# Head sums one round sooner and latent values in the first query rounds

**Trace summary.** The page is one execution under the profiler, slowest core; times in us unless marked ns, Lnnn a source line. Parts: engine busy times, 40 slices in busy tenths (PEclk is TensorE's granted clock), DMA queues, the critical chain, the costliest instruction groups (busy, mean ns, idle before and its releaser), DMA issues.

```text
span 2015.3 us, 29593 instructions
## 1 busy us (share of the span) xinstructions
PE 1912.1 (95%) x11518; PEld 1604.6 (80%) x11518; DVE 1366.3 (68%) x2448; ACT 922.4 (46%) x1623; POOL 27.8 (1%) x56
## 2 busy tenths in 40 slices
PE   7999999999999999999999989999999989999987
PEld 3777456688888888887756888999999879999877
DVE  6665475688787887765567666665776755776764
ACT  3345465554433231354556655444444643544552
POOL 0000000000000000000000000000000000000000
PEclk9999999999999999999999999999999999999998
DMA  7331021255355555322131345454554325554323
GB/s 284 123 108 58 28 116 43 69 184 175 109 202 202 194 183 207 142 89 92 51 143 64 126 159 193 168 173 162 167 159 137 95 94 164 161 159 136 105 79 99
DMA packets 56473, 272.18 MB, mean 135 GB/s; under 512 B 6416, under 2 KB 7568, under 8 KB 39184
## 3 DMA queue, kind: packets, MB, share of 16 engines
q1 hardware_dynamic: 48848, 225.40, 32.7%
q0 software_dynamic: 7488, 44.90, 6.4%
HBM read 269.22 MB, written 1.05 MB: 134 GB/s over the span
## 4 chain that ended last, share of the span: by engine, by line
PE 73%; DVE 12%; ACT 8%; issue 5%; DMA 1%; SPq 0%; ACTq 0%; DVEq 0%
PE bank L563 18%; PE bank L565 17%; PE bank L564 17%; ACT w_parts L1409 3%; PE bank L906 2%; DVE small_lo L1928 2%; PE bank L914 2%; PE bank L599 2%; PE bank L715 2%; PE bank L1187 1%; PE bank L1188 1%; PE bank L1189 1%; PE bank L1003 1%; PE bank L610 1%; ACT small_hi L1407 1%
## 5 line engine op out<-in xcount | busy, mean ns | idle before, releaser
L563 PE MATMUL bank<-h_hi,small_hi 128*128 128x256 f32 (+3 forms) x992 | 312.5, 315 | 12.3 <-DVE small_lo L1928 6.2
L565 PE MATMUL bank<-h_hi,small_lo 128*128 128x256 f32 (+3 forms) x992 | 302.3, 305 | 0.0
L564 PE MATMUL bank<-h_lo,small_hi 128*128 128x256 f32 (+3 forms) x992 | 302.2, 305 | 0.0
L1928 DVE TENSOR_TENSOR small_lo<-ring,small_hi 128x1024 fp32r<-128x1024 f32 (+2 forms) x196 | 227.2, 1171 | 106.3 <-ACT small_hi L1407 104.6
L564 PE MATMUL bank<-h_parts,w_parts 128*128 128x256 f32 (+1 forms) x784 | 262.7, 335 | 0.0
L1931 DVE TENSOR_TENSOR w_parts<-ring,w_parts 128x2048 fp32r<-128x2048 f32 x87 | 199.3, 2291 | 90.0 <-ACT w_parts L1409 90.0
L1409 ACT ACTIVATE w_parts<-ring 128x2048 fp32r<-128x2048 f32 x86 | 164.0, 1907 | 174.4 <-PE bank L565 174.4
L563 PE MATMUL bank<-b_parts,w_parts 128*128 128x256 f32 (+1 forms) x656 | 218.8, 334 | 1.5 <-DVE w_parts L1931 1.1
L565 PE MATMUL bank<-b_parts,w_parts 128*128 128x256 f32 (+1 forms) x656 | 217.9, 332 | 0.0
L564 PE MATMUL bank<-b_parts,w_parts 128*128 128x256 f32 (+1 forms) x656 | 217.8, 332 | 0.0
L563 PEld LDWEIGHTS bank<-h_hi,small_hi 128*128 128x128 f32 (+2 forms) x992 | 188.3, 190 | 26.8 <-issue 13.9
(11 more groups left out here) (297 smaller groups left out, 3836.6 us busy)
## 6 DMA issues: line engine op xcount, KB each, us to landing
ring<-in_w SPq DMA_DIRECT2D x204, 512.0 KB, 3.5
ring<-in_w SPq DMA_DIRECT2D x96, 1024.0 KB, 4.8
lowrank<-in_rows POOLq DMA_DIRECT2D x24, 1024.0 KB, 5.2
prob<-in_rows POOLq DMA_DIRECT2D x24, 512.0 KB, 3.8
wide<-in_ada SPq DMA_DIRECT2D x8, 1024.0 KB, 9.9
ring<-in_w SPq DMA_DIRECT2D x16, 288.0 KB, 2.9
lowrank<-in_bias POOLq DMA_DIRECT2D x2, 2048.0 KB, 11.2
x<-in_x SPq DMA_DIRECT2D x2, 1024.0 KB, 9.9
```

The lines of the kernel that those rows point to most:

```text
L563: pe.matmul(ps, w[0][:, k, :], hi, start=k == 0, stop=False)
L564: pe.matmul(ps, w[0][:, k, :], lo, start=False, stop=False)
L565: return pe.matmul(ps, w[1][:, k, :], hi, start=False, stop=k == nk - 1)
L1928: dve.tensor_tensor(small_lo[:, slot, 0:size], small[:, slot, 0:size], small_hi[:, pair, 0:size].bitcast(F32), ALU.subtract).then_inc(*sig ...
```

**Timings so far.**

- median of 3: 2017.03 us (2014.93 to 2017.22)
- the profiled execution: its time: 2017.22 us
- its span: 2015.3 us
- TensorE matmul busy: 1912.1 us (95%)
- VectorE busy: 1366.3 us (68%)
- ScalarE busy: 922.4 us (46%)
- TensorE share of the chain that ended last: 73%
- mean granted TensorE clock: 0.986

**Computes.**

```python
def mixer_proj(h, w_in, g_qa, w_uq, g_kva, w_ukv, g_mq, g_mk, g_nq, g_nk):
    ...
    mq = (rms_norm(c_q, g_qa) @ w_uq).reshape(b_, s_, MLA_HEADS, MLA_QK)
    kv = (rms_norm(c_kv, g_kva) @ w_ukv).reshape(b_, s_, MLA_HEADS, MLA_NOPE + MLA_V)
    k_nope, mv = kv[..., :MLA_NOPE], kv[..., MLA_NOPE:]
    k_rope = jnp.broadcast_to(k_r[:, :, None, :], (b_, s_, MLA_HEADS, MLA_ROPE))
    mk = jnp.concatenate([k_nope, k_rope], axis=-1)
    mq = rms_norm(mq, g_mq)
    mk = rms_norm(mk, g_mk)
    ...
    nv = na[:, :, 2]
```

**Change tried.** In the key rounds, the head sum, the norm and the scaling of a head come one round behind its copy, not two. The four latent value products stand in query rounds 0 to 3, ahead of the head sum. The head sum and the norm of query 7 move from before attention into its first round, behind the first score; the rotations of queries 6 and 7 and the scaling of query 7 are done in rounds 0, 2 and 1 of attention. The load of `bias`, which overwrites the latent buffers, waits for the last query projection in place of the last latent value product.

```diff
--- before.py
+++ after.py
@@ -52,7 +52,6 @@
 GRID, KW, KH = 64, 16, 8
 NEG = -1e30
 AHEAD = 3
-VALUES_AT = (2, 4, 7)
 LINE = 128
 TURN_BANKS, VALUE_BANKS, GATE_BANKS = (0, 1, 2, 3, 4), (5,), (6, 7)
 FILL_FROM, FILL_STEPS = (34, 18), (4, 2)
@@ -843,25 +842,16 @@
                 project_heads("nk", 0)
                 pe.wait_ge(*event("kr_gain", l))
                 rotate(("krot", l), krope[NOPE:QK, 2, TC:TT], ("krot_sin", l))
-                for i in range(NH + 2):
+                for i in range(NH + 1):
                     if i < NH and i % 2 == 0:
                         ps = next_bank("mk", l, i // 2, until=("copied", "mk", l, i + 1))
                         mm = linear(ps[:, :], weights("uk", l, i // 2), lambda k: ckv[:, k, :], ("normed", "ckv", l))
                         full(mm, "mk", l, i // 2)
-                    if i > 1:
-                        head_sum("mk", i - 2, l, TT)
+                    if i:
+                        head_sum("mk", i - 1, l, TT)
 
                     if i < NH:
                         nv_tile(l, i // 4, i % 4)
-
-                def latent_values(t):
-
-                    w = weights("uv", l)
-                    ps = next_bank("mv", l, 0, t, until=("v_copied", "mv", l, 0, t))
-                    for k in range(2):
-                        mm = pe.matmul(ps[:, :], ckv[:, k, P * t:P * t + P], w[:, k, :], start=k == 0, stop=k == 1)
-                    full(mm, "mv", l, 0, t)
-
                 def turn_query(i):
 
                     pe.wait_ge(*event("normed", ("mq", i), l, 0))
@@ -876,21 +866,23 @@
                                 pe.wait_ge(*event("cq_lo", l, k))
                             mm = split_product(ps[0:QK, 0:cw], w, k, cq_hi[k][:, t0:TT], cq_lo[:, k, t0:TT], 6)
                         full(mm, "mq", l, i)
+                    if i < 4:
+                        w = weights("uv", l)
+                        ps = next_bank("mv", l, 0, i, until=("v_copied", "mv", l, 0, i))
+                        for k in range(2):
+                            mm = pe.matmul(ps[:, :], ckv[:, k, P * i:P * i + P], w[:, k, :], start=k == 0, stop=k == 1)
+                        full(mm, "mv", l, 0, i)
                     if i:
                         head_sum("mq", i - 1, l, cw)
                     if i > 1:
                         turn_query(i - 2)
-                    if i in VALUES_AT:
-                        latent_values(VALUES_AT.index(i))
-                head_sum("mq", NH - 1, l, cw)
 
                 def last_queries(u):
 
                     if u == 0:
-                        latent_values(3)
-                    if u == 1:
                         turn_query(NH - 2)
-                    if u == 4:
+                        head_sum("mq", NH - 1, l, cw)
+                    if u == 2:
                         turn_query(NH - 1)
 
                 def head_tiles(gname, qs, ks, vs, rows, qcol, nk):
@@ -1269,7 +1261,7 @@
         def _(pool):
             for l in range(L):
 
-                pool.wait_ge(*event("psum_full", "mv", l, 0, 3))
+                pool.wait_ge(*event("psum_full", "mq", l, NH - 1))
                 pool.dma_start(bias[:, :, :, :], dram["bias"][l]).then_inc(*signal("bias_in", l, by=16))
                 for b in range(ROWS, 48 if l == 0 else 0):
 
@@ -1572,31 +1564,26 @@
                     if i < NH:
                         act.wait_ge(*event("copied", "mk", l, i))
                         square(("mk", i), l, 0, 1, mk[0:NOPE, i, :], slice(0, NOPE), kr=i < 4)
-                    if i > 1:
-                        rms(("mk", i - 2), l, QK, QK, TT, ("k_ready", l, i - 2))
+                    if i:
+                        rms(("mk", i - 1), l, QK, QK, TT, ("k_ready", l, i - 1))
                     if i < NH:
                         j, t = divmod(i, 4)
                         copy_values("nv", l, j, t, nv[:, t, 256 * j:256 * j + 256], ("nv", l, j, t))
-                def latent_values(t):
-                    copy_values("mv", l, 0, t, mv[:, t, :], ("mv", l, 0, t))
-
                 for i in range(NH):
                     if i < NH - 2:
                         split_weights(("uq", l, i + 2), 1)
                     if i < NH:
                         act.wait_ge(*event("copied", "mq", l, i))
                         square(("mq", i), l, 0, 1, mq[0:QK, i, t0:TT], slice(0, QK))
+                    if i < 4:
+                        copy_values("mv", l, 0, i, mv[:, i, :], ("mv", l, 0, i))
                     if i:
                         rms(("mq", i - 1), l, QK, QK, cw, ("normed", ("mq", i - 1), l, 0))
-                    if i in VALUES_AT:
-                        latent_values(VALUES_AT.index(i))
-
-                rms(("mq", NH - 1), l, QK, QK, cw, ("normed", ("mq", NH - 1), l, 0))
 
                 def split_gate(g, u):
 
                     if g[0] == "mla" and u == 0:
-                        latent_values(3)
+                        rms(("mq", NH - 1), l, QK, QK, cw, ("normed", ("mq", NH - 1), l, 0))
                     if g[0] == "mla" and u in (4, 8):
                         split_half(place["g1", l, 0][0], u // 4 - 1)
                     for i, a in split_turn(l, tile_index(l, g, u)):
@@ -2260,8 +2247,8 @@
                         r = slice(NOPE * (i % 2), NOPE * (i % 2) + NOPE)
                         dve.wait_ge(*event("psum_full", "mk", l, i // 2))
                         dve.tensor_copy(mk[0:NOPE, i, :], bank(("mk", l, i // 2))[r, :]).then_inc(*signal("copied", "mk", l, i))
-                    if i > 1:
-                        v = i - 2
+                    if i:
+                        v = i - 1
                         dve.wait_ge(*event("rs", ("mk", v), l))
                         r = given("rs", (("mk", v), l))
                         dve.scalar_tensor_tensor(mk[0:NOPE, v, :], mk[0:NOPE, v, :], p("g_mla_k", l)[0:NOPE, :],
@@ -2299,12 +2286,8 @@
                     dve.tensor_copy(y_heads(y0 + pair)[:, qcol:qcol + T], bank((g, "Y", pair))[:, 0:T]).then_inc(*signal("y_copied", g, pair))
 
                 def with_tile(g, u):
-                    if (g[0], u) == ("mla", 1):
-                        rope_query(NH - 2)
-                    if (g[0], u) == ("mla", 2):
-                        scale_query(NH - 1)
-                    if (g[0], u) == ("mla", 4):
-                        rope_query(NH - 1)
+                    if g[0] == "mla" and u < 3:
+                        (lambda: rope_query(NH - 2), lambda: scale_query(NH - 1), lambda: rope_query(NH - 1))[u]()
                     i = tile_index(l, g, u)
                     first = 16 if l else 32
                     if i == first:
```

**After the run.** Slower: a run takes 0.64% more time than it did.

The changed kernel takes 2030.58 us (median of 5, 2027.37 to 2031.76), the kernel before 2017.03 us (median of 5, 2014.82 to 2018.72): ratio 1.0064 [1.0053, 1.0077]. It is slower by 0.64%.

The account below looks back on a forecast made before the run. TensorE was taken to set the pace, with only a few short stalls moved. Layer 0 keys +1.7, head of attention 0 and layer 1 -0.5 us sum to +1.2 us: 2018.2 us, between 2014.0 and 2022.5 us.

Parts of the forecast that it names:

- The head of attention in layer 0: Fourth value product's 1.6 us bank wait goes, query 6's rotation waits as long, query 7's sum sits behind: counted 0.
- Layer 1: Key and query rounds of layer 1: +0.8 for keys, -3.8 for the first query, +2.5 given back, together -0.5 us.
- the key stall: Layer 1 keys: the first head's sum waits for ScalarE's square, ending at 971.4 against 970.6 us, a loss of 0.8 us.
- the queries' last rounds and first scores: Layer 1: rounds 4 to 7, without value products, wait for the chain on the other two engines, giving back about 2.5 us.
- The -3.8 us for the first query's wait: Layer 1 queries: two latent value products ahead of the first query's sum remove its 2.1 us wait and similar clock loss.
- The keys in layer 0: Layer 0 key rounds: +3.1 stall, +1.7 clock behind it, -1.4 and -1.7 at the last key, together +1.7 us.
- The stall at the first head sum: Layer 0 keys: TensorE idles 3.1 us behind the first value tile until ScalarE's square of the first head ends.
- The clock loss behind it: Layer 0 keys: about 1.7 us behind the new 3.1 us stall, as much as behind the old 1.9 us wait.
- The last key's wait: Layer 0 keys: the 1.9 us wait for the last key's square shrinks to about half a microsecond; 1.7 us clock loss goes.

**Why the prediction was wrong.**

No change (+1.2 us, range 2014.0 to 2022.5 us) was forecast; the change cost 0.64%, 2030.58 us against 2017.03.

**The main cause: at the head of attention, the last queries' rotations and the last head sum take banks in which scores stand.** A turn of banks makes TensorE, which works in order, wait until the last user's reader is done, and that reader is an engine that works in order too. In layer 0 the rotation of query 6 takes the bank of the first score. VectorE must first wait for ScalarE's norm of query 6 (until 247.64 us), scale that query and rotate query 5 (until 249.6) before it reduces that score at 249.65, and ScalarE's exponential follows at 250.38, so TensorE stands still for 3.85 us. The next scores wait 0.83 us until ScalarE has read the sum of query 7 out of its bank, and the rotation of query 7 another 1.95 us for the exponential of a later score. In layer 1 it is the first score that waits, 3.29 us, for VectorE to read the rotation of query 5 out of its bank.

This is shown by a run that changes nothing but bank numbers: with banks of their own for the rotations of queries 6 and 7 and the sum of query 7 the changed kernel took 2020.88 us, ratio 1.0029 [1.0019, 1.0040] where the change as it was has 1.0064 [1.0053, 1.0077]. With query 5's rotation in a bank of its own too, it is 1.0016 [0.9998, 1.0033]. With the query half of the change alone, the keys as they were, the ratio was 1.0060 [1.0041, 1.0079].

Two things stay open. The kernel before has waits of this kind too (1.59 and 1.69 us in layer 0, for the exponentials of scores whose banks are wanted), and it was not run with banks of its own for them, so a part of what these banks recover may be an old loss and not the change's. And in layer 1 the banks bring back only half: with all of them queries and head took 67.01 us, for 70.27 in the whole change and 63.63 with the keys changed alone. There TensorE then waits 1.79 and 1.22 us for VectorE's scaling of the last two queries, which is the order and no bank.

The Trainium skill, page "TensorE: Matmul & The Clock Gate", section "Architectural detail: the array is 16× 32×32, not 1× 128×128", says that ScalarE and VectorE run their queues strictly in order. The trace agrees: the first score began at 246.32 us, and VectorE, though idle until 247.64, turned to it only at 249.65, when the scaling and the rotation issued ahead of it were done. The Trainium skill, page "PSUM — Partial Sum Buffer", section "PSUM bank collisions raise a hardware error", wants semaphores to guard such hand-overs by bank and quadrant, or simply by bank. No run here took a guard away. What the runs show is the price of two of them, 3.85 and 3.29 us, and that other banks leave 1.00 us of the first and, in place of the second, a wait of 1.79 us.

Step by step:

- **The head of attention in layer 0 was counted as 0.** The prediction said that the rotation of query 6 takes the bank of the first score and "waits as long" as the value product did, 1.6 us. This step failed, and it is the main one: the stretch from the first score to the neighbourhood attention went from 57.15 to 62.10 us, +4.95. The wait was carried over as a number. But before, 2.7 us of TensorE work (a value product and the last head sum) stood ahead of the first score and gave VectorE time to clear its queue. The change takes that work away from there, so the score comes sooner against VectorE, which reads it 3.33 us after its start and not 1.06, and the wait grows by as much, from 1.59 to 3.85 us. The trace of before would have given it: VectorE's scaling and rotation lay between 241.42 and 243.4 us, under those two products. The clock behind the wait was put at nothing, too; it cost an estimated 1.6 to 2.5 us (below).
- **Layer 1 was counted as -0.5 us and came to +5.9**, keys +2.0, queries +0.4, head +3.5: over all its terms the largest gap. The waits were right in kind: the key stall was 0.95 us (0.8 forecast), but the last key's sum waited 0.72 us, too (0.30 before), and the keys took 2.0 us more; the 2.1 us wait for the first query's square went, and for the queries' last rounds and first scores, forecast at 2.5 us, the first score's wait alone was 3.29. Left out was what the clock does behind that wait: the granted clock was 0.50, the 1.2 GHz level, over the 13.5 us behind the first score, where it had been 1.00. Queries and head together took 70.27 us for 66.38. The -3.8 us for the first query's wait was nearer: with the keys changed alone the queries of layer 1 took 32.22 us for 34.97, -2.75.
- **The keys in layer 0 were counted as +1.7 us and took +5.45, of which 0.7 came back with the queries.** The stall at the first head sum was right, 3.24 us for 3.1. The clock loss behind it was taken as 1.7 us from a 1.9 us stall; in this profile it was about 3.0: the head sum took 1.00 us from its start to the next product's for 0.46 otherwise, and the value tile behind it 5.72 us for 3.26 (160.36 to 166.08 us). In the five other profiles with this stall the keys took 42.76 to 42.79 us, so there the clock cost 1.5 us less, about the 1.7 forecast, and 1.45 us of the miss is scatter of this one profile. The last key's wait shrank to 0.72 us, not 0.5, and the clock behind it was whole, as forecast. The keys' half of the change alone costs 1.0019 [1.0009, 1.0029].
- **The sum.** What was forecast at +1.7, 0 and -0.5 us came to +4.7, +4.95 and +5.9 in the profile, 15.6 us. Most waits were seen where they came; their sizes at the head of attention, and the clock behind them, were not.

Both repairs together remove the loss: with own banks for the last queries and the first key's sum behind the second value tile the changed kernel took 2014.74 us, ratio 1.0005 [0.9993, 1.0017]. So neither the shorter lag of the head sums nor the earlier latent values has a measurable net cost, though in the trace of that kernel the keys still took 1.3 and 2.4 us more than before. How the 0.64% divides is known only roughly: own banks recover 0.35 to 0.5%, and the key half alone costs 0.1 to 0.3%. For that half the cause is in part argued: with the first key's sum moved alone the time was 1.0059 [1.0041, 1.0076], not apart from 1.0064, and with the keys changed alone the key and query rounds and the heads of attention added to the same 250.8 us as before.

The clock is a part of the cost and not only a sign of waiting. With four products that nobody reads in the 3.85 us wait of layer 0, the stretch took 59.61 us, where three kernels with the same order and no filling took 61.17, 61.76 and 62.10; the total of that run, 1.0076 [1.0054, 1.0098], doesn't part from 1.0064, so this rests on the trace alone. The Trainium skill, page "TensorE: Matmul & The Clock Gate", section "What's actually happening", calls the low clock the default state, which activity releases. The trace goes with it: from 250 to 260 and from 260 to 270 us, behind the wait, the granted clock was 0.56 and 0.59, and 0.67 and 0.81 in the same place with the wait filled.

**What to carry to other kernels.**

When work moves out from in front of a wait, the wait must be worked out anew: follow the engine that ends it through its whole queue from that point, and see what it did under the work that goes. Where two turns hand out the same banks, list who follows whom in each bank at the seam, and give the operations of the seam banks that the other turn doesn't use; this cost no instruction here and recovered more than half of the loss. To a stall of TensorE add the clock behind it. As an estimate from this kernel that is half the stall's length to all of it: 1.5 us in five profiles and 3.0 in one behind 3.24 us, and 1.6 to 2.5 us behind 3.85.

**What the runs showed of the hardware.**

- The half clock came behind waits as short as 1.25 us: in the kernel with both repairs, the rotation behind that wait was followed at 244.83 us by a head sum of 1.99 us, 1.02 us at full clock. Over 242 to 258 us its granted clock was 0.68. The length of the wait doesn't settle it: in the changed kernel with banks of their own for the last queries and no other edit, the same wait of 1.25 us was followed by a head sum of 1.10 us and a granted clock of 1.00 over the next 4 us.
- The same stall of 3.24 us was followed by half clock at once in one profile (the head sum took 1.99 us, the keys of layer 0 44.22 us) and a little later in five others (1.07 to 1.35 us, 42.76 to 42.79 us). One profile's stage thus carries a scatter of 1.5 us in a place of this kind.
- A product of 512 columns in fp32, two records each, started every 0.86 us at full clock (eight lasted 7.03 us from first start to last end, four 3.60). From a head sum's start to that of the product behind it the rows show only 0.46 us, since that product's first record already starts beside the sum's second. Between two such products of 512 columns they show 0.86 us (241.92 to 242.78 before), and that is the number to count with.
